# Expert products ordered pass by pass, high parts first and the weight's low part last

## The edit

PE's stream in the expert stage is put in another order; no product is added or left out. In each quarter the eight matmuls of high by high come first, then the eight of row low by weight high, then the eight of row high by weight low, and each pass has its own wait ahead of it. The transposes of the first gated half stand after two of the three passes of quarter 3, where they stood after half of it. In the down products, a pass covers both column halves, and the transposes of the second half and of the next rows stand after the second of six passes. DVE's order has one swap: the low part of the second hidden half comes ahead of the low part of weight piece 5.

```diff
-                    def hidden(j, e, q, done, ks=range(KD)):
-                        if ks[0] == 0:
-                            wait_lo(pe, e, q)
-                        for k in ks:
-                            w = slice(k * FH, (k + 1) * FH)
-                            last = three_passes(ps[:, q, 0:FH], xhi[:, k], xlo[:, k], whi[:, q, w], wlo[:, q, w], k == 0, k == KD - 1)
...
+                    def hidden_highs(e, q):
+                        wait_hi(e, q)
+                        for k in range(KD):
+                            nc.tensor.matmul(ps[:, q, 0:FH], xhi[:, k], whi[:, q, k * FH:(k + 1) * FH], start=(k == 0), stop=False)
+                    def hidden_low_x(q):
+                        for k in range(KD):
+                            nc.tensor.matmul(ps[:, q, 0:FH], xlo[:, k], whi[:, q, k * FH:(k + 1) * FH], start=False, stop=False)
+                    def hidden_low_w(e, q, done):
+                        wait_lo(pe, e, q)
+                        for k in range(KD):
+                            last = nc.tensor.matmul(ps[:, q, 0:FH], xhi[:, k], wlo[:, q, k * FH:(k + 1) * FH], start=False, stop=(k == KD - 1))
+                        last.then_inc(done, 1)
...
+                    def down(h, a, w, first=False, end=False):
+                        for col in range(2):
+                            for f in range(2):
+                                n_ = slice(f * D + col * HALF, f * D + (col + 1) * HALF)
+                                last = nc.tensor.matmul(ps[:, 6 + col], a[:, 2 * h + f], w[:, 4 + h, n_], start=(first and f == 0), stop=(end and f == 1))
...
                     def body(e, j, first, ahead):
+                        pe.wait_ge(xhi_ready, j + 1)
+                        hidden_highs(e, 0)
                         pe.wait_ge(xlo_ready, j + 1)
-                        hidden(j, e, 0, gd[0])
-                        hidden(j, e, 1, ud[0])
-                        hidden(j, e, 2, gd[1])
-                        hidden(j, e, 3, ud[1], range(KD // 2))
+                        hidden_low_x(0)
+                        hidden_low_w(e, 0, gd[0])
+                        for q, done in ((1, ud[0]), (2, gd[1])):
+                            hidden_highs(e, q)
+                            hidden_low_x(q)
+                            hidden_low_w(e, q, done)
+                        hidden_highs(e, 3)
+                        hidden_low_x(3)
                         transpose_hidden(j, 0)
-                        hidden(j, e, 3, ud[1], range(KD // 2, KD))
-                        pe.wait_ge(alo_ready, j * 2 + 1)
-                        wait_lo(pe, e, 4)
+                        hidden_low_w(e, 3, ud[1])
+                        pe.wait_ge(ahi_ready, j * 2 + 1)
+                        wait_hi(e, 4)
                         pe.wait_ge(y_act, j + 1)
                         pe.wait_ge(y_dve, j + 1)
-                        down(e, 0, 0)
+                        down(0, ahi, whi, first=True)
+                        pe.wait_ge(alo_ready, j * 2 + 1)
+                        down(0, alo, whi)
                         transpose_hidden(j, 1)
                         transpose_rows(j + 1)
-                        down(e, 0, 1)
+                        wait_lo(pe, e, 4)
+                        down(0, ahi, wlo)
+                        pe.wait_ge(ahi_ready, j * 2 + 2)
+                        wait_hi(e, 5)
+                        down(1, ahi, whi)
                         pe.wait_ge(alo_ready, j * 2 + 2)
+                        down(1, alo, whi)
                         wait_lo(pe, e, 5)
-                        down(e, 1, 0)
-                        down(e, 1, 1).then_inc(d_done, 1)
+                        down(1, ahi, wlo, end=True).then_inc(d_done, 1)
...
                         gated(j, 1)
+                        a_lo(j, 1)
                         first(lambda: split_lo(e, 5))
-                        a_lo(j, 1)
                         h_part(j + 1)
```

More of the change, by code:

```diff
@@ L710, in transpose_rows, with wait_hi @@
                         last.then_inc(turned, 1)
-                    def hidden(j, e, q, done, ks=range(KD)):
-                        if ks[0] == 0:
-                            wait_lo(pe, e, q)
-                        for k in ks:
-                            w = slice(k * FH, (k + 1) * FH)
-                            last = three_passes(ps[:, q, 0:FH], xhi[:, k], xlo[:, k], whi[:, q, w], wlo[:, q, w], k == 0, k == KD - 1)
-                        if ks[-1] == KD - 1:
-                            last.then_inc(done, 1)
+                    def wait_hi(e, q):
+                        if q == 0:
+                            pe.wait_ge(hi_first, e + 1)
+                        elif q == 5:
+                            pe.wait_ge(hi_last, e + 1)
+                        else:
+                            pe.wait_ge(hi_done, e * 4 + q)
+                    def hidden_highs(e, q):
[10 more added lines that the diff above has]
+                        last.then_inc(done, 1)
                     def transpose_hidden(j, h):
```

## What the kernel has to compute

```python
xs = h[slot_t].reshape(n_chunks, MOE_CHUNK, d)

def expert_block(args):
    xc, e = args
    return (jax.nn.silu(xc @ w_gate[e]) * (xc @ w_up[e])) @ w_down[e]

ys = lax.map(expert_block, (xs, chunk_e))
```

## Baseline

| what | before |
|---|---|
| median of 3 runs | 3140.39 us (3140.23 to 3143.47) |
| profiled execution, own time / span | 3132.95 us / 3131.2 us |
| PE busy (whole span) | 2594.7 us, 83% |
| DVE / ACT / POOL busy | 1728.5 / 1183.3 / 945.0 us |
| mean granted TensorE clock | 0.928 |
| PE idle ended by the hidden's low part, L845 | 69.0 us, 59 times |
| PE idle ended by the gated hidden, L840 | 19.6 us, 29 times |
| PE idle ended by the row's low part, L835 | 17.9 us, 18 times |

### Profiler output for the unedited kernel

How to read it: one execution, slowest core, us unless ns; L and a number is a source line. 1 busy time by engine, 2 the same in 40 slices (tenths; PEclk the granted TensorE clock), 3 DMA queues, 4 the chain that set the end, 5 groups by cost and what they waited for, 6 DMA issues and landing times. The chain is left out here.

```text
span 3131.2 us, 39247 instructions
## 1 busy us (share of the span) xinstructions
PE 2594.7 (83%) x12942; PEld 1877.8 (60%) x12943; DVE 1728.5 (55%) x1877; ACT 1183.3 (38%) x1546; POOL 945.0 (30%) x736
## 2 busy tenths in 40 slices
PE   2599838889589889946999999999999859988872
PEld 1379726657378788835455445445455448887772
DVE  6488865545575665552345345345345453556676
ACT  0421133341365554532134144144133333555663
POOL 0132059963032222230044044044035001232333
PEclk9899969999699999965999999999999879999996
DMA  9411013350475666550211211111111043557676
GB/s 396 152 40 44 10 37 107 119 178 30 175 281 209 239 263 241 201 215 19 93 27 54 67 27 54 47 39 50 55 37 27 34 179 137 214 197 298 262 291 226
DMA packets 96046, 420.66 MB, mean 134 GB/s; under 512 B 10560, under 2 KB 27456, under 8 KB 67808
## 3 DMA queue, kind: packets, MB, share of 16 engines
q1 hardware_dynamic: 77088, 343.17, 30.4%
q0 software_dynamic: 18880, 76.55, 6.8%
HBM read 379.19 MB, written 48.89 MB: 137 GB/s over the span
## 5 line engine op out<-in xcount | busy, mean ns | idle before, releaser
L194 PE MATMUL ps<-w_low,x_high 128*128 128x256 f32 x1504 | 439.2, 292 | 18.9 <-DVE x_low L835 17.9
L195 PE MATMUL ps<-w_high,x_low 128*128 128x256 f32 x1504 | 429.2, 285 | 0.0
L196 PE MATMUL ps<-w_high,x_high 128*128 128x256 f32 x1504 | 428.7, 285 | 0.0
L825 DVE TENSOR_TENSOR w_low<-w_raw,w_high 128x2048 fp32r<-128x2048 f32 x160 | 407.8, 2576 | 26.0 <-ACT w_high L771 24.3
L771 ACT CAST w_high<-w_raw 128x2048 fp32r<-128x2048 f32 x184 | 347.9, 1907 | 128.5 <-DMA w_raw<-in_experts 127.6
L1879 PE MATMUL ps<-work 128*128 128x512 f32 x768 | 335.5, 595 | 13.0 <-DMA work<-in_ssm_xbc 9.4
L2018 POOL TENSOR_SCALAR work<-work,small 128x256 f32<-128x256 f32 x128 | 167.2, 1306 | 496.9 <-DMA work<-acs_rows 264.3
L194 PEld LDWEIGHTS ps<-w_low,x_high 128*128 128x128 f32 x1504 | 291.8, 194 | 36.7 <-issue 31.4
L195 PEld LDWEIGHTS ps<-w_high,x_low 128*128 128x128 f32 x1504 | 292.2, 194 | 0.4
L196 PEld LDWEIGHTS ps<-w_high,x_high 128*128 128x128 f32 x1504 | 292.0, 194 | 0.0
L1879 PEld LDWEIGHTS ps<-work 128*128 128x128 f32 x768 | 144.8, 191 | 189.4 <-issue 179.6
(11 more groups left out here) (401 smaller groups left out, 5202.4 us busy)
## 6 DMA issues: line engine op xcount, KB each, us to landing
w_raw<-in_experts SPq DMA_DIRECT2D x192, 1024.0 KB, 6.1
work<-in_ada_w SPq DMA_DIRECT2D x6, 4096.0 KB, 18.8
work<-in_ada_w SPq DMA_DIRECT2D x96, 256.0 KB, 2.7
yrows<-work POOLq DMA_DIRECT2D x47, 512.0 KB, 3.0
work<-acs_rows SPq DMA_DIRECT2D x16, 1024.0 KB, 8.6
work<-in_ssm_xbc SPq DMA_DIRECT2D x24, 512.0 KB, 3.6
work<-in_hy_in SPq DMA_DIRECT2D x10, 1024.0 KB, 4.8
hrows<-work SPq DMA_DIRECT2D x4, 2048.0 KB, 6.9
```

Of the source, the lines that this page charges most:

```text
L194: nc.tensor.matmul(out_, lh, rl, start=start, stop=False)
L195: nc.tensor.matmul(out_, ll, rh, start=False, stop=False)
L196: return nc.tensor.matmul(out_, lh, rh, start=False, stop=stop)
L825: nc.vector.tensor_tensor(wlo[:, q], raw[:, slot[q]], whi[:, q].bitcast(f32), ALU.subtract).then_inc(lo_done, 1)
```

## A guess before measuring

It took DVE's loop to bound one-chunk experts and PE to be nearly full in experts of several chunks; 7 us from the former plus 5 us from the latter gave 12 us off, 3129 us, range 3117 to 3141 us.

## Timing with the edit

The kernel needs nearly the same time, 0.45% more.

| what | before | after |
|---|---|---|
| median | 3139.05 us (8 runs) | 3153.57 us (8 runs, 3146.64 to 3159.58) |
| ratio to before | | 1.0045, 95% interval 1.0034 to 1.0055 |
| span of the profiled execution | 3131.2 us | 3150.7 us |
| DVE busy | 1728.5 us | 1698.6 us |
| mean granted TensorE clock | 0.928 | 0.924 |

The changed kernel is slower by 14.5 us. The profiled executions are 19.5 us apart, as that of the kernel before, 3132.95 us by its own time, was faster than any of its eight runs. First PE's waits after the change: who waited, for whom, us in total, times, longest. They answer to the earlier trace rows and to the table of waits before.

A forecast was written before the change was run, and what follows sets the result against it.

The forecast's parts named there:

- PE's waits for the hidden's low part: On PE: with the high passes first, nearly all of the 69.0 us idle for the hidden's low part can be covered.
- First chunks of several: Experts of several chunks, first chunk: PE gains about 1 us, the swapped split delays the next rows about as much; zero.
- Later chunks: Last chunk of several, and the one after a one-chunk expert: 0.3 to 0.6 us kept, about 5 us over both layers.
- Only chunks: One-chunk experts: loop unchanged but for the swap, which falls into DVE's lost time; 0.34 us in each of 20 periods, 7 us.
- the loop goes through DVE behind GpSimd: One-chunk experts, period near 23.9 us: DVE's loop sets it; the piece 5 split takes 5.08 us as POOL's subtraction holds on.
- the course of the first chunks as a rival: First chunks: DVE idles for the second hidden half, rows 1.5 us later than PE gained, about 12 chunks; 3153 us; slower 0.07.

## Afterwards

### Why the prediction was wrong

The forecast was 3129 us, 12 us faster than the 3140.39 us known then; measured were 3153.57 us against 3139.05 us, 14.5 us slower. The main cause is the one swapped pair of lines on DVE. With it undone and PE's new order kept, the kernel took 3121.19 us, 32 us less than with both; with the swap alone on the old order it took 3163.87 us, 24.0 us more than before. The new order alone gains 18.7 us, and the swap takes back more than that.

Why the swap costs: DVE runs in order. The hidden's low part can't be made until PE has transposed the second gated half and ACT has cast it, while the split of weight piece 5 was ready to go. Behind both stands the part of the next chunk's rows, and ACT's cast of those rows waits for that. In a first chunk of several (the first of an expert with more than one chunk of 128 rows) DVE now idles 1.58 us ahead of the low part, the rows' part starts 18.25 us instead of 16.27 us after the chunk's start, and PE, though done sooner, waits for the rows: 40.8 us in all after the change, 12.7 us with the swap undone.

The steps of the prediction:

- *PE's waits for the hidden's low part can nearly all be covered.* Right: 69.0 us became 2.6 us. But covered waits came back elsewhere, as PE reached the next thing sooner: the wait for the gated half grew from 19.6 to 54.7 us.
- *First chunks of several: PE gains 1 us, the swapped split pushes the rows back by as much, zero.* This step failed, and it decides the sign. Their period rose from 21.04 to 22.83 us, which over 13 periods is 23.4 us (two of them are the only chunks of a layer's last expert, which have no next weights either). Both terms were off: the new order alone gained 0.36 us a period and not 1 us, and the swap cost 1.70 us on the old order and 2.15 us on the new one. Before the change, in the chunk looked at, the rows' low part was finished at 2732.84 and PE's last down product at 2733.08, so the rows had next to no slack. After it the rows' part came 1.97 us later in the mean, and the period grew by 1.78 us.
- *Later chunks (the second or later of an expert) keep 0.3 to 0.6 us each, 5 us.* Right in direction, undersized: 1.01 us in each of 15, 15.2 us. In these the new order is free of the swap (no weight is split in them), and PE fills nearly the whole period.
- *Only chunks (experts with a single chunk): the change leaves their loop as it is, but for the swap, which falls into time that DVE lost anyway; 0.34 us less in each of 20, 7 us.* The second half of this held. DVE's split began 3.06 us later in the mean and took 3.14 us instead of 4.88 us, as less of GpSimd's subtraction was still ahead of it; the stretch from the second gated half to the next rows' part went from 6.51 to 6.31 us, and to 6.12 us with the swap alone on the old order. That the loop goes through DVE behind GpSimd was right too: with 15/16 of GpSimd's subtraction left out, and no swap, these chunks take 22.01 us instead of 24.39 us and the kernel 3065.67 us. And where that time is not lost, the swap costs more: with the subtraction cut, the kernel took 3142.20 us with the swap and 3065.67 us without, 76.5 us apart instead of 32 us. What failed is that the loop stays as it is. In the profiled executions weight piece 4 came late (first gated half 12 us or more after the chunk's start) in 11 of the 17 such chunks with a whole period after the change and in 2 before, so the first gated half started 1.27 us later in the mean and the period was 0.46 us longer, 17 times, 7.9 us. In the chunks with piece 4 early the period fell from 23.98 to 23.44 us.

The prediction named the course of the first chunks as a rival, DVE idle until the second half is turned, in about 12 chunks, at 3153 us, and gave the slower outcome a chance of 0.07. That mechanism is what happened. That its figure meets the measured 3153.57 us is in part luck: it had 5 us of gain in the later chunks where there were 15.2 us, and nothing in the only chunks, which cost 7.9 us.

GpSimd and DVE: in a one-chunk expert of the kernel before, DVE's split of a weight piece began at 2833.52, while GpSimd was subtracting (2831.50 to 2836.46), and ended at 2838.60, 2.14 us after GpSimd; alone it takes 2.28 us. DVE's subtraction with one operand in PSUM, inside the same stretch, took its usual 0.42 us (2831.93). With 15/16 of GpSimd's subtraction left out the split took 2.29 us. The Trainium skill, page "SBUF — State Buffer", section "Who interferes with whom", says that a DVE instruction with two SBUF inputs contends with a GpSimd instruction that reads SBUF, and that the port pair they share is an exclusive lock; the trace agrees, with 5.08 us for the split that came second and 2.29 us without GpSimd in its way.

What stays open is why weight piece 4 lands late more often. The kernels with both the new order and the swap have 11 late of 17, with GpSimd's subtraction whole or cut; the new order without the swap has 4, or 5 with the subtraction cut, the swap alone 5, the kernel before 2, in one profiled execution each. No run was made to part this from the rest. Nor was a run made with the clock as the only difference; the new order without the swap was the fastest of the kernels with the whole subtraction and had the lowest mean granted clock in its profiled execution, 0.919, so the clock doesn't explain the order of the times.

### What to carry to other kernels

Before two instructions of an in-order engine are swapped, look at what each waits for and what stands behind both: the one that is ready should not stand behind one that hangs on another engine's round trip. Judge a reordering by kind of iteration: PE's new order alone gained 0.91 us in one kind, 0.36 us in the second and nothing in the third, and only the two halves run apart showed that a good change (18.7 us faster) was buried under a bad one (24 to 32 us slower). Where two chains end within a few tenths of a us, as PE's and the rows' did, a saving on one is worth little (0.36 us where 1 us was forecast), and a delay on the other is paid nearly in full (1.78 of 1.97 us).

### What the runs showed of the hardware

GpSimd's subtraction of 2048 columns (4.9 us) is much dearer than it looks on an engine that is busy 30% of the time: with it cut to 0.82 us the kernel fell from 3121.19 to 3065.67 us, and DVE's subtraction of two SBUF operands, which it had blocked, from 5.08 to 2.29 us. And the granted clock can fall to 0.50 (1.2 GHz) behind idle time of under 3 us: after the change behind 2.90 us and another 0.68 us, for 3.4 us. It does not follow that bunching the idle time did it. In the kernel before, one such chunk with idle times of 0.66 to 2.39 us stayed at 1.00, while in the next one PE idled 2.41 us up to 2855.49, and the clock from 2855 to 2858 was 0.50.
